# A second feed-forward in 64x64 quarters of TensorE's array

## The diff under test

`NO` becomes 80, so `LEAD` is 0. `up1` and `dn1` get functions of their own. Each product becomes four, one for each pair of a row half and a column half of the weight block, each in its 64x64 quarter of the array. The two row halves write to two different banks, and VectorE adds them: for "up", two output tiles share a pair of banks and leave with a copy, an add and the ReLU with the norm's factor; for "dn", with two adds onto the residual. Three pairs of banks are used in turn. ScalarE squares two hidden tiles at a time. The weights, their slots and the ring are the same.

```diff
--- before.py
+++ after.py
@@ -43,7 +43,7 @@
 SHORT = ND + 2
 YC = ND // L5
 
-NO = 96
+NO = CH + ST
 OWN = ND - NO
 LEAD = NO - CH - ST
 NQ = CH + ST
@@ -65,6 +65,17 @@
                 SLOT_END.append(_parts)
         GROUP_END.append(_parts)
 SLOTS = len(SLOT_END)
+
+
+DUO_BANKS = [(5, 6), (0, 1), (2, 3)]
+DUOS_UP = FT // 2
+
+
+def duo_evacs(v):
+
+    return GROUP0["up1"] + (2 * (v + 1) if v < DUOS_UP else FT + v - DUOS_UP + 1)
+
+
 
 
 _q = GROUP0["q1"]
@@ -1067,6 +1078,50 @@
                         last = mm(out, wt[:, i], H[:, k, 0:n_cols], start=(k == 0), stop=(k == FT - 1))
                     last.then_inc(tile_done, 1)
 
+            def quarter_products(out_at, cols, wt, x, first, last):
+
+                for r, c in ((0, 0), (1, 1), (0, 1), (1, 0)):
+                    ins = mm(PS[half(c), out_at[r], cols], wt[half(r), half(c)], x[half(r)], start=first, stop=last)
+                return ins
+
+            def duo_banks(v):
+
+                if v == 0:
+                    pe.wait_ge(tile_evac, GROUP0["ao"] + 3)
+                elif v < 3:
+                    pe.wait_ge(tile_evac, GROUP0["ao"] + 3 + 2 * v)
+                else:
+                    pe.wait_ge(tile_evac, duo_evacs(v - 3))
+                return DUO_BANKS[v % 3]
+
+            def up1_group(j, wait=None):
+
+                s = SLOT0["up1"] + j // 2
+                if j % 2 == 0:
+                    slot_in(s)
+                    duo_banks(j // 2)
+                wt = ring[s % RING].rearrange("p (k c) -> p k c", k=KT)[:, :, (j % 2) * P:(j % 2 + 1) * P]
+                cols = slice((j % 2) * NO, (j % 2 + 1) * NO)
+                for k in range(KT):
+                    if wait is not None:
+                        wait(k)
+                    last = quarter_products(DUO_BANKS[j // 2 % 3], cols, wt[:, k], XG[:, k, 0:NO], k == 0, k == KT - 1)
+                last.then_inc(tile_done, 1)
+
+            def dn1_group(j):
+
+                banks = duo_banks(DUOS_UP + j)
+                for part in range(2):
+                    s = SLOT0["dn1"] + 2 * j + part
+                    slot_in(s)
+                    wt = ring[s % RING].rearrange("p (k c) -> p k c", c=P)
+                    for i in range(FT // 2):
+                        k = part * (FT // 2) + i
+                        if j == 0:
+                            pe.wait_ge(h_ready, DUOS_UP * 2 + k // 2 + 1)
+                        last = quarter_products(banks, slice(0, NO), wt[:, i], H[:, k, 0:NO], k == 0, k == FT - 1)
+                    last.then_inc(tile_done, 1)
+
             def sum_bank(u, what):
 
                 pe.wait_ge(squared, what)
@@ -1086,14 +1141,22 @@
             def xg_wait(first):
                 return lambda k: pe.wait_ge(xg_ready, first + k + 1)
 
-            def mlp(l, xg0, u, what, n_cols):
-                x = lambda k: XG[:, k, 0:n_cols]
-                tall_group(f"up{l}", 0, x, n_cols, xg_wait(xg0))
-                norm_sums(u, what, n_cols)
+            def mlp0():
+                x = lambda k: XG[:, k]
+                tall_group("up0", 0, x, ND, xg_wait(0))
+                norm_sums(0, KT, ND)
                 for j in range(1, FT):
-                    tall_group(f"up{l}", j, x, n_cols)
+                    tall_group("up0", j, x, ND)
                 for j in range(KT):
-                    deep_group(f"dn{l}", j, n_cols, FT * l if j == 0 else None)
+                    deep_group("dn0", j, ND, 0 if j == 0 else None)
+
+            def mlp1():
+                up1_group(0, xg_wait(2 * KT))
+                norm_sums(5, 3 * KT + 3, NO)
+                for j in range(1, FT):
+                    up1_group(j)
+                for j in range(KT):
+                    dn1_group(j)
 
             def out_products():
                 pe.wait_ge(gh_ready, 2 * NPAIR)
@@ -1194,9 +1257,9 @@
 
             def dense():
                 out_products()
-                mlp(0, 0, 0, KT, ND)
+                mlp0()
                 attention()
-                mlp(1, 2 * KT, 5, 3 * KT + 3, NO)
+                mlp1()
 
             first_slot()
             slot(1, (6, 4))
@@ -1544,10 +1607,15 @@
                 act.wait_ge(sum_done, u + 1)
                 fn(dst, PS[:, 7, 0:dst.shape[1]], ACT.Sqrt, bias=prm_col(eps), scale=scale).then_inc(root_ready, 1)
 
-            def hidden(l, n_cols):
+            def hidden0():
                 for i in range(FT):
-                    act.wait_ge(tile_evac, GROUP0[f"up{l}"] + i + 1)
-                    fn(H[:, i, 0:n_cols], H[:, i, 0:n_cols], ACT.Square).then_inc(h_ready, 1)
+                    act.wait_ge(tile_evac, GROUP0["up0"] + i + 1)
+                    fn(H[:, i], H[:, i], ACT.Square).then_inc(h_ready, 1)
+
+            def hidden1():
+                for v in range(DUOS_UP):
+                    act.wait_ge(tile_evac, duo_evacs(v))
+                    fn(H[:, 2 * v:2 * v + 2, 0:NO], H[:, 2 * v:2 * v + 2, 0:NO], ACT.Square).then_inc(h_ready, 1)
 
             sq_flat = SQ[:, :, :].rearrange("p k t -> p (k t)")
 
@@ -1590,11 +1658,11 @@
             def dense():
                 norm_inputs("out", 1, 0)
                 root(0, RD, "eps", 1.0 / D)
-                hidden(0, ND)
+                hidden0()
                 attention()
                 norm_inputs("ao", 3, OWN)
                 root(5, RD[:, 0:NO], "eps", 1.0 / D)
-                hidden(1, NO)
+                hidden1()
                 for k in range(KT):
                     act.wait_ge(tile_evac, GROUP0["dn1"] + k + 1)
                     act.dma_start(y[:, k], XR[:, k, CH:ND]).then_inc(stored, 16)
@@ -2247,10 +2315,28 @@
                 dve.wait_ge(root_ready, u + 1)
                 o(v.reciprocal(ap, ap))
 
-            def hidden(l, n_cols):
+            def hidden0():
                 for i in range(FT):
-                    bank = group_bank(GROUP0[f"up{l}"] + i)
-                    stt(H[:, i, 0:n_cols], PS[:, bank, 0:n_cols], 0.0, RD[:, 0:n_cols], ALU.max, M).then_inc(tile_evac, 1)
+                    bank = group_bank(GROUP0["up0"] + i)
+                    stt(H[:, i], PS[:, bank, 0:ND], 0.0, RD, ALU.max, M).then_inc(tile_evac, 1)
+
+            def hidden1():
+                rd = RD[:, 0:NO].unsqueeze(1).broadcast_to((P, 2, NO))
+                for u in range(DUOS_UP):
+                    dve.wait_ge(tile_done, GROUP_END[GROUP0["up1"] + 2 * u + 1])
+                    a, b = [PS[:, bank, 0:2 * NO].rearrange("p (j t) -> p j t", j=2) for bank in DUO_BANKS[u % 3]]
+                    h = H[:, 2 * u:2 * u + 2, 0:NO]
+                    o(v.tensor_copy(h, a))
+                    o(tt(h, b, h, A))
+                    stt(h, h, 0.0, rd, ALU.max, M).then_inc(tile_evac, 2)
+
+            def add_dn1():
+                for j in range(KT):
+                    dve.wait_ge(tile_done, GROUP_END[GROUP0["dn1"] + j])
+                    x = XR[:, j, OWN:ND]
+                    low, high = DUO_BANKS[(DUOS_UP + j) % 3]
+                    o(tt(x, PS[:, low, 0:NO], x, A))
+                    tt(x, PS[:, high, 0:NO], x, A).then_inc(tile_evac, 1)
 
             def scaled(name, j, dst, lo):
                 bank = group_bank(GROUP0[name] + j)
@@ -2328,7 +2414,6 @@
                 v.tensor_copy(VW[:, :], PS[:, VALUE_BANK, 0:256])
                 v.tensor_copy(VS[CH:KEYS, :], PS[0:ST, VALUE_BANK, 256:512])
                 turned(0)
-                v.memset(XO[:, :, 0:LEAD], 0.0)
                 probs(1)
                 head_values(0).then_inc(heads_ready, 1)
                 turned(1)
@@ -2337,13 +2422,13 @@
             def dense():
                 add_tiles("out", 0)
                 inverse(0, RD)
-                hidden(0, ND)
+                hidden0()
                 add_tiles("dn0", 0)
                 attention()
                 add_tiles("ao", OWN)
                 inverse(5, RD[:, 0:NO])
-                hidden(1, NO)
-                add_tiles("dn1", OWN)
+                hidden1()
+                add_dn1()
 
             dve.wait_ge(shift_ready, 16)
             v.tensor_copy(Z[:, :, 0:1], ZL[:, :, 0:1])
```

## The program it belongs to

```python
D_MODEL = 1024
D_FF = 4 * D_MODEL

def ffn(x, g_norm, w1, w2):
    h = jnp.square(jax.nn.relu(rms_norm(x, g_norm) @ w1))
    return x + h @ w2
...
        xp = ffn(xp, norm_ffn[layer], ffn_w1[layer], ffn_w2[layer])
        xs = ffn(xs, norm_ffn[layer], ffn_w1[layer], ffn_w2[layer])
```

## Where the time went without the edit

| what | value |
| --- | --- |
| time, median of 3 runs | 648.87 us (646.9 to 737.36) |
| the profiled execution's own time | 644.33 us |
| its span on the slowest core | 642.6 us |
| spans of the eight cores | 632.5 to 642.6 us |
| busy: PE, PEld, DVE, ACT | 94%, 87%, 41%, 26% |
| chain that ended last: PE, DVE | 85%, 8% |
| an add of an output tile to the residual on VectorE (L2244), mean | 283 ns |
| the same chain: L1052, L1067 | 24%, 19% |

### Its profile

The page is one execution under the profiler, slowest core; times in us unless marked ns, Lnnn a source line. Parts: engine busy times, 40 slices in busy tenths (PEclk is TensorE's granted clock), DMA queues, the critical chain, the costliest instruction groups (busy, mean ns, idle before and its releaser), DMA issues.

```text
span 642.6 us, 16577 instructions; the slowest of 8 cores (632.5 to 642.6 us)
## 1 busy us (share of the span) xinstructions
PE 606.3 (94%) x7408; PEld 561.1 (87%) x7408; DVE 264.5 (41%) x813; ACT 164.9 (26%) x411; POOL 1.6 (0%) x6
## 2 busy tenths in 40 slices
PE   3999797999999999989999999999999899999998
PEld 2888586887888887878879999999999799999998
DVE  2676989855375566574432111100016611110000
ACT  4401012115165455644413111101002231110000
POOL 0000000000000000000000000000000000000000
PEclk9999898798697989997999999999999899999999
DMA  8995201001118000001079999977867377888200
GB/s 230 329 316 120 51 19 23 24 23 33 25 19 297 8 5 4 4 6 68 6 270 284 341 340 355 325 269 263 266 241 255 110 263 274 306 279 310 84 6 9
DMA packets 34950, 103.79 MB, mean 162 GB/s; under 512 B 18112, under 2 KB 21536, under 8 KB 23616
## 3 DMA queue, kind: packets, MB, share of 16 engines
q1 hardware_dynamic: 25808, 98.14, 45.7%
q10 hardware_dynamic: 9008, 4.57, 3.2%
q0 software_dynamic: 64, 0.03, 0.0%
HBM read 100.16 MB, written 2.80 MB: 160 GB/s over the span
## 4 chain that ended last, share of the span: by engine, by line
PE 85%; DVE 8%; ACT 2%; DMA 2%; issue 1%; SPq 1%; ACTq 0%; DVEq 0%
PE PS L1052 24%; PE PS L1067 19%; PE PS L508 14%; PE PS L795 3%; DMA XF<-in_xT 2%; PE PS L814 2%; PE PS L816 2%; PE PS L719 2%; PE PS L1008 2%; PE PS L562 1%; PE PS L559 1%; PE PS L579 1%; PE PS L693 1%; PE PS L619 1%; PE PS L833 1%
## 5 line engine op out<-in xcount | busy, mean ns | idle before, releaser
L2244 DVE TENSOR_TENSOR XR<-PS,XR 128x144 f32<-128x144 f32 (+1 forms) x32 | 8.9, 283 | 133.8 <-PE PS L1067 115.4
L2253 DVE SCALAR_TENSOR_TENSOR H<-PS,RSTD 128x144 f32<-128x144 f32 (+1 forms) x64 | 18.1, 283 | 96.0 <-PE PS L1052 95.8
L508 PE MATMUL PS<-XNB,WB 128*128 128x264 f32 (+1 forms) x192 | 43.9, 380 | 4.6 <-DVE Z L1642 4.6
L1052 PE MATMUL PS<-XG,WB 128*128 128x144 f32 (+1 forms) x384 | 45.8, 280 | 0.0
L1052 PE MATMUL PS<-XG,RB 128*128 128x96 f32 (+1 forms) x384 | 45.5, 279 | 0.0
L1052 PEld LDWEIGHTS PS<-XG,WB 128*128 128x128 f32 x384 | 45.3, 191 | 0.0
L1067 PE MATMUL PS<-H,RB 128*128 128x96 f32 (+1 forms) x384 | 45.3, 280 | 0.0
L1052 PEld LDWEIGHTS PS<-XG,RB 128*128 128x128 f32 x384 | 45.2, 191 | 0.1
L1067 PEld LDWEIGHTS PS<-H,RB 128*128 128x128 f32 x384 | 44.9, 191 | 0.0
L1550 ACT ACTIVATE H<-H 128x144 f32<-128x144 f32 (+1 forms) x64 | 19.5, 304 | 97.2 <-DVE H L2253 97.1
L508 PEld LDWEIGHTS PS<-XNB,WB 128*128 128x128 f32 x192 | 34.7, 202 | 10.2 <-issue 5.4
(11 more groups left out here) (420 smaller groups left out, 1111.7 us busy)
## 6 DMA issues: line engine op xcount, KB each, us to landing
WB<-in_wd SPq DMA_DIRECT2D x24, 1024.0 KB, 5.7
RB<-in_wd SPq DMA_DIRECT2D x24, 1024.0 KB, 5.6
WR<-in_wd SPq DMA_DIRECT2D x12, 1024.0 KB, 6.0
XF<-in_wd SPq DMA_DIRECT2D x12, 1024.0 KB, 7.0
EX<-in_wd SPq DMA_DIRECT2D x6, 1024.0 KB, 7.9
WB<-in_w SPq DMA_DIRECT2D x4, 1024.0 KB, 24.0
WR<-in_w SPq DMA_DIRECT2D x3, 1024.0 KB, 11.0
XF<-in_xT SPq DMA_DIRECT2D x8, 264.0 KB, 9.4
```

Of the source, the lines that this page charges most:

```text
L508: last = mm(out, wt[:, k, wc], XNB[:, k, lo:hi], start=(k == 0), stop=(k == KT - 1))
L1052: last = mm(out, wt[:, k], x(k), start=(i == 0), stop=(i == KT - 1))
L2253: stt(H[:, i, 0:n_cols], PS[:, bank, 0:n_cols], 0.0, RD[:, 0:n_cols], ALU.max, M).then_inc(tile_evac, 1)
```

## Expected

TensorE was taken to bound the second feed-forward; quarters save 36.5 us (113.5 to 77), and 1.5 us is added for VectorE's last add and the weights: 648.9 - 36.5 + 1.5 = 614 us, range 602 to 634.

## On the chip

Run time went up by 6.4%.

| | before | changed |
| --- | --- | --- |
| time, median | 648.86 us (646.9 to 737.36) | 694.48 us (689.25 to 706.91) |
| ratio | 1 | 1.0644, 95% interval 1.0593 to 1.0696 |
| profiled execution's own time | 644.33 us | 689.25 us |
| spans of the eight cores | 632.5 to 642.6 us | 670.2 to 687.5 us |
| start of the second feed-forward, median of the cores | 518.8 us | 533.8 us |

The change made the kernel slower by 6.4%, some 42 us. The last two rows say where, and they are read from each core's timeline: the first matmul of "up" in the second feed-forward, and the end of the core's span. The feed-forward that was to shrink by 36 us grew by 30 us. And it began 15 us later, though the stage ahead of it had only lost padding. In the profiled executions that makes 45 us.

A forecast was written before the change was run, and what follows sets the result against it.

The forecast's parts named there:

- What bounds the stage before: Second feed-forward: TensorE bounds it, a 128x128 record every 110.8 ns, 222 ns a product; weight load, not 96 columns, sets pace.
- The pace of the quarters: Second feed-forward: 18.7 ns a record at 80 columns, 150 ns a product; 512 products take 77 us instead of 113.5.
- Leaving out 16 columns alone would bring almost nothing: 128x128 products at 96 columns: the weight load sets the pace, so dropping 16 columns alone gains almost nothing.
- VectorE's passes hidden: Second feed-forward: VectorE's second and third pass hide behind TensorE except one add at the end, about 0.3 us.
- The weights would just keep up: Second feed-forward: weights wanted at about 435 GB/s; 19 slots need about 66 us at 300 GB/s, just fitting into 77.
- The rival named: Second feed-forward: 8,192 short instructions can't be supplied or issued at pace; 30 ns a record, kernel 659 us; slower by over 2%: 0.06.

## Afterwards

### Why the prediction was wrong

The forecast was 614 us, 35 less than before. It came out 6.4% slower (ratio 1.0644), some 42 us more: a median of 694.48 us against 648.86. What was said, step by step:

**What bounds the stage before: right.** TensorE, at 110.8 ns a record and 222 ns a product, not set by the 96 columns: with 80, on a core whose clock was at 1.00, a record still took 110.9 ns (451 in 50 us).

**The pace of the quarters: right in a burst, wrong for the stage, and this is the step that failed.** The forecast read a pace from short bursts of the mixers (the layer's earlier stages), 18.7 ns for a record of 80 columns, between what 64 and 128 had shown, and let it hold for all 512 products, 77 us. In bursts the records do start every 17.4 ns. But TensorE has 4,096 of them, with as many loads, and gets its instructions in portions of 256, 128 records each. While the weights stream a portion comes every 5.0 us, and later about every 3.8, though TensorE is done with one in 2.2 (128 times 17.4 ns). So the stage took 148.5 us instead of the 118.7 of before (from its first matmul to the core's end), and not the 84 that the forecast amounts to (118.7 - 36.5 + 1.5). This is the main cause. Four numbers show it: quarters with the 96 columns kept took 676.05 us, 4.5% over before, with a feed-forward of 148.7 us; when only 32 of the columns were multiplied, the clock fell to 0.50 and a burst grew from 2.87 to 3.63 us, and yet the feed-forward took 149.5 us; without the bytes of the weights, with 96 columns, it fell to 120.3 us; and in that state 64 or 96 columns gave 120.0 and 120.3 us, with the idle time taking up the difference. The Trainium skill, "Runtime: NRT & Kernel Launch", section "Instruction fetch mechanics", has instructions fetched in blocks of 256 (16 KiB) over a transfer queue of the engine's own while the current block runs. The traces agree: TensorE has 6,144 instructions more than before, and the queue of instructions 24 packets of 16 KB more. The section adds that the cost of a block's boundary is mostly hidden. That holds for the stage before, where 128 records last 14 us and TensorE never stops, and not here, where they last 2.2.

**"Leaving out 16 columns alone would bring almost nothing": wrong, and by much.** The columns do cost nothing at full clock (110.9 and 110.8 ns a record, above). But ahead of the feed-forward, in the attention, TensorE waits for others and its granted clock falls to 0.50, in the kernel before too. There, with 96 columns, it was back at 1.00 after 3.4 or 10.2 us on all eight cores. With the padding left out and nothing else changed, it stayed at 0.50 from the attention to the end on seven of eight cores, and the kernel took 763.5 us, 116 us more. In the changed kernel this made the feed-forward begin at 533.8 us instead of 518.8 (523.3 with the padding kept); the clock rose 1.4 to 3.9 us after the quarters had begun. It is the second cause, about 13 us of the 42 (the ratio was 1.0644, and 1.0446 with the padding kept). The Trainium skill, "TensorE: Matmul & The Clock Gate", Part 1, says that the throttled state is the default and activity releases it. The trace agrees only in part: on the seven cores PE was busy for 50 of 50 us, and the clock stayed at 0.50; on the eighth it stayed at 1.00 through the same products.

**VectorE's passes hidden: right.** It is busy 1.95 of 10 us in "up", its share of the chain that ended last stayed at 8%, and from the last matmul to the core's end it is 2.7 us instead of 2.4, the one add of 0.3 us that was forecast.

**The weights would just keep up: not put to the test.** At the pace of the portions TensorE wanted 1 MB in 5.0 us, 210 GB/s, and the ring stayed full. (The forecast's 263 to 355 GB/s for the transfers left out slices of 241 and 255.) The transfers mattered the other way round: they slowed the instructions, by 28 us (148.7 against 120.3 us).

**The rival named** (8,192 short instructions in a row can't be supplied, a record takes 30 ns, 659 us) was the true mechanism. It got a chance of 0.06 and 30 ns, where the whole stage came to 36 ns a record (148.5 us over 4,096), and it lacked the clock. The profile before would have allowed a better chance for it. The longest run at 17.5 ns a record or less was 87 records, less than a portion, so a whole portion at that pace had never been seen. And TensorE already had stops in the mixers behind quick runs that the profile puts down to nothing but "issue", on the slowest core 0.91 us that ended at 208.96 us and 0.69 us that ended at 275.22 us; whether they are late portions isn't shown. With 16 KB to a packet of the instruction queue and 58 packets for 16,577 instructions, the size of a portion could have been guessed, and with it a demand of 16 KB every 2.4 us where the stage before had asked for 16 KB every 14 us.

### What to carry to other kernels

Count instructions as a stream with a rate of its own: when a change splits matmuls into more and shorter ones, divide the records of a portion (128 pairs here) by their pace and compare it with the time in which portions arrive (3.65 us here with hardly anything else moving, 5.0 beside a weight stream). A pace seen in a burst shorter than one portion says nothing about a stage. In this kernel even the quicker of the two, 32 portions at 3.65 us, takes 117 us, as long as the 118.7 us of the stage before, so the quarters had next to nothing to win. And before columns that "cost nothing" are taken out, look at the granted clock behind every stall: here the same products with 16 columns fewer ran on at 0.50 on seven of eight cores and cost 116 us.

### What the hardware showed that was not expected

- Padding can pay: with 96 columns for 80 wanted, the clock was back at 1.00 within 10.2 us of its dip on all eight cores (90 records in 10 us); with 80, seven of eight stayed at 0.50 (243 records in 50 us) for 253 us and more.
- The clock can be irrelevant: with 32 columns in the quarters the stage ran at 0.50 and took 149.5 us, with 96 columns at 0.83 to 1.00 it took 148.7.
- Four quarters side by side do work as hoped while instructions last: 14.8 ns from record to record at 64 columns, 20.7 at 96 and 25.6 at 120 (burst length less the last record, over 127), a load and a matmul in each.
- The queue of instructions takes only 0.8% of the transfer engines' time, and yet a portion takes 5.0 us beside the weights and 3.65 us without their bytes. Whether it waits behind the weights' packets or for memory was not tried.
